# Gate columns spread over the query products, ada steps moved, and two pairs of the output projection's k tiles between the attention heads

## What was changed

The gate's column matmuls (`ada_columns(2, 1)`) become `gate_columns(h)`, two columns after each head's query product. Eight of the ada steps of the heads run before the queries' rotation on VectorE. The scores use two banks, and the third head's scores run after the values. The first two pairs of the projection's first group run after heads 4 and 5, with high parts in buffers of their own, and the groups of the projection use other banks. `ada_columns(3, ...)` moves behind the projection, with `ada_columns(4, ...)`, and the columns are read after the residual. A square root on ScalarE runs ahead of the last squares.

```diff
+    early_high = [at(f"early_high{i}", M + 8192 + 1024 * i, [1024], F32R) for i in range(2)]
...
-        S_BANK = (4, 5, 0)
+        S_BANK = (4, 5)
+        OUT_BANK = ((0, 1), (6, 7), (4, 5), (6, 7))
+        EARLY_PAIRS = 2
...
+            def gate_columns(h):
+                if h == 0:
+                    pe.wait_ge(mod_read, 2)
+                if h % 4 == 0:
+                    pe.wait_ge(ada_op, 2 * STEPS + STEPS - 1 + h // 4)
+                for c in (2 * h, 2 * h + 1):
+                    mm = pe.matmul(ps[:, 1, 2 * KT + c:2 * KT + c + 1], acc[c // 8][:, c % 8 * P:(c % 8 + 1) * P], ones[:, 0:1],
+                                   start=True, stop=True, skip_group_check=True)
+                if h % 4 == 3:
                     mm.then_inc(acc_used, 1)
...
                          lambda k: cT[:, k, :], 4).then_inc(qn_mm, 1)
+                gate_columns(h)
...
-                b = S_BANK[h % 3]
-                if h >= 3:
-                    pe.wait_ge(s_max, h - 2)
+                b = S_BANK[h % 2]
+                if h >= 2:
+                    pe.wait_ge(s_max, h - 1)
...
-            for h in range(3):
+            for h in range(2):
                 scores(h)
             pooled(3)
...
-            ada_columns(2, 1)
+            def out_pair(n, pair):
+                pe.wait_ge(w_lo, pair_no("wout", n, pair) + 1)
+                for k in (2 * pair, 2 * pair + 1):
...
+            scores(2)
             pe.wait_ge(v_out, 4)
             for h in range(HEADS):
                 turn_probs(h)
                 if h + 3 < HEADS:
                     scores(h + 3)
                 mix(h)
+                if h in (4, 5):
+                    out_pair(0, h - 4)
+            pe.wait_ge(o_out, HEADS - 1)
+            gate_rows(0, 2)
+            for n in range(4):
                 if n == 1:
-                    ada_columns(3, 0)
-            ada_columns(4, 0)
+                    pe.wait_ge(pT_out, HEADS)
+                for pair in range(8):
+                    if n or pair >= EARLY_PAIRS:
+                        out_pair(n, pair)
+            ada_columns(3, 0)
+            ada_columns(4, 1)
... ScalarE
                 if h == HEADS:
-                    weight_high("wout", 0, 0)
+                    weight_high("wout", 0, 2)
                 if h >= 2:
                     outs(h - 2)
+                if h in (4, 5):
+                    weight_high("wout", 0, h - 4)
...
+            act.activation(stat[:, 60:62], ones[:, 0:2], ACT.Sqrt)
             y_squares(3)
... VectorE
             pool_group(2, WINDOWS[2])
+            ada(8)
             dve.wait_ge(qpe_mm, 2)
...
+                if h in (6, 7):
+                    weight_low("wout", 0, h - 6)
                 if h <= HEADS:
-                    ada(4 if h < 2 else 3 if h > 6 else 2)
+                    ada(1 if h in (3, 5) else 2)
...
-                    if n == 3 and j == 5:
-                        shift_column(mod2[:, 1, :], 3, V_B3)
-                        dve.nop().then_inc(mod2_ready, 1)
...
             gated_y(3)
-            scale_column(mod2[:, 0, :], 4, V_B4, V_G2)
-            dve.nop().then_inc(mod2_ready, 1)
...
-            weight_low("wq", 0, 0)
+            shift_column(mod2[:, 1, :], 3, 0, V_B3)
+            dve.nop().then_inc(mod2_ready, 1)
+            scale_column(mod2[:, 0, :], 4, 1, V_B4, V_G2)
+            dve.nop().then_inc(mod2_ready, 1)
             dve.wait_ge(x1_sq, 1)
...
-            weight_low("wq", 0, 1)
+            weight_low("wq", 0, 0)
```

More of the change, by code:

```diff
@@ L341, in high_of @@
             cols = cols_of(kind, n)
-            return bufs[(order.index(n) * 8 + j) % len(bufs)][:, 0:2 * cols].rearrange("p (k n) -> p k n", k=2)
+            at_ = order.index(n) * 8 + j
+            if kind == "wout":
+                if at_ < EARLY_PAIRS:
+                    return early_high[at_][:, 0:2 * cols].rearrange("p (k n) -> p k n", k=2)
+                at_ -= EARLY_PAIRS
+            return bufs[at_ % len(bufs)][:, 0:2 * cols].rearrange("p (k n) -> p k n", k=2)
         def weight_parts(kind, n, k):
@@ L620, in ada_columns @@
             def ada_columns(i, bank):
-                pe.wait_ge(mod_read, i)
+                pe.wait_ge(mod_read, min(i, 3))
                 for h in range(2):
@@ L636, in ada_columns @@
                                            start=True, stop=True, skip_group_check=True)
+                    mm.then_inc(acc_used, 1)
+            def gate_columns(h):
[7 more added lines that the diff above has]
+                if h % 4 == 3:
                     mm.then_inc(acc_used, 1)
@@ L819, in _ @@
                     for tt in range(TT):
-                        if n >= 2 and k == 0:
-                            pe.wait_ge(y_out, (n - 2) * 2 + tt + 1)
-                        mm = split3(ps[:, 4 + (n % 2) * 2 + tt, :], cat_high(k)[:, tt * P:(tt + 1) * P],
+                        if n == 3 and k == 0:
+                            pe.wait_ge(y_out, 2 + tt + 1)
+                        mm = split3(ps[:, OUT_BANK[n][tt], :], cat_high(k)[:, tt * P:(tt + 1) * P],
                                     catL[:, k, tt * P:(tt + 1) * P], wh, wl, k == 0, k == KT - 1)
-                    if k % 2:
-                        mm.then_inc(w_used, 1)
-                if n == 1:
-                    ada_columns(3, 0)
-            ada_columns(4, 0)
+                mm.then_inc(w_used, 1)
+            scores(2)
+            pe.wait_ge(v_out, 4)
+            for h in range(HEADS):
+                turn_probs(h)
+                if h + 3 < HEADS:
+                    scores(h + 3)
+                mix(h)
+                if h in (4, 5):
[3 more added lines that the diff above has]
+            for n in range(4):
+                if n == 1:
+                    pe.wait_ge(pT_out, HEADS)
[4 more added lines that the diff above has]
+            ada_columns(4, 1)
             pe.wait_ge(diag2, 2)
@@ L1131, in y_squares @@
                 for tt in range(TT):
-                    b = 4 + (n % 2) * 2 + tt
+                    b = OUT_BANK[n][tt]
                     act.activation(y1[:, tt, n * W:(n + 1) * W], ps[:, b, :], ACT.Square,
@@ L1137, in _ @@
                 for j in range(8):
-                    if n or j >= 1:
+                    if n or j >= 3:
                         weight_high("wout", n, j)
                     if n == 0 and j == 3:
-                        gate_out(0, 1)
+                        gate_out(0, 2)
                     if n and j == 2:
                         y_squares(n - 1)
+            act.activation(stat[:, 60:62], ones[:, 0:2], ACT.Sqrt)
             y_squares(3)
@@ L1331, in ada @@
                         dve.wait_ge(acc_used, 2 * (i - 2) + h + 1)
+                    if k == 0 and i == 4:
+                        dve.wait_ge(w_used, pair_no("wout", 0, h) + 1)
                     if k == 0 and (i, h) == (4, 1):
@@ L1366, in gate_column, with scale_column, shift_column @@
                 dve.nop().then_inc(gcol_ready, 1)
-            def scale_column(dst, i, bias, g):
-                seq(dve.scalar_tensor_tensor(dst, part_sums(i, 0), 1.0, vcols[:, bias:bias + KT], ALU.add, ALU.add))
+            def scale_column(dst, i, bank, bias, g):
+                seq(dve.scalar_tensor_tensor(dst, part_sums(i, bank), 1.0, vcols[:, bias:bias + KT], ALU.add, ALU.add))
                 dve.nop().then_inc(mod_read, 1)
                 seq(dve.tensor_tensor(dst, dst, vcols[:, g:g + KT], ALU.mult))
-            def shift_column(dst, i, bias):
-                seq(dve.tensor_tensor(dst, part_sums(i, 0), vcols[:, bias:bias + KT], ALU.add))
+            def shift_column(dst, i, bank, bias):
+                seq(dve.tensor_tensor(dst, part_sums(i, bank), vcols[:, bias:bias + KT], ALU.add))
                 dve.nop().then_inc(mod_read, 1)
@@ L1414, in _ @@
             ada(20)
-            scale_column(mod1[:, 0, :], 0, V_B1, V_G1)
+            scale_column(mod1[:, 0, :], 0, 0, V_B1, V_G1)
             ada(24)
-            shift_column(mod1[:, 1, :], 1, V_B0)
+            shift_column(mod1[:, 1, :], 1, 0, V_B0)
             dve.wait_ge(xn_out, KT)
@@ L1522, in maxima @@
                 s = s_sb[h % 3]
-                seq(dve.scalar_tensor_tensor(s[:], ps[:, S_BANK[h % 3], 0:3 * P], SCALE, mask[:], ALU.mult, ALU.add))
+                seq(dve.scalar_tensor_tensor(s[:], ps[:, S_BANK[h % 2], 0:3 * P], SCALE, mask[:], ALU.mult, ALU.add))
                 for qb in range(TT):
@@ L1544, in _ @@
                     normalise(h - 2)
-                if h == 4:
+                if h == 2:
                     gate_column(0, 2, 1, V_B2, V_PO1)
+                if h in (6, 7):
+                    weight_low("wout", 0, h - 6)
                 if h <= HEADS:
-                    ada(4 if h < 2 else 3 if h > 6 else 2)
+                    ada(1 if h in (3, 5) else 2)
             def gated_y(n):
@@ L1552, in gated_y @@
                     dve.wait_ge(y_sq, 2 * n + tt + 1)
```

(7 more changed lines are left out.)

## What the kernel has to compute

```python
mod = silu(c) @ ada_w + ada_b                      # 2048 x 12288
shift1, scale1, gate1, shift2, scale2, gate2 = split(mod, 6)
h = rms_norm(x, pre_mix_g) * (1 + scale1) + shift1
proj = h @ w_in                                    # pooling channels | q latent | kv latent | rope key
y_pool = multiscale_pool(proj[..., :1024], ...)    # 8 k tiles of the concatenation
y_mla = mla_attention(...)                         # 8 heads, chunk mask, softmax: the other 8 k tiles
y = concatenate([y_pool, y_mla]) @ w_out           # 2048 x 2048
x = x + gate1 * rms_norm(y, post_mix_g)
h = rms_norm(x, pre_ffn_g) * (1 + scale2) + shift2
x = x + gate2 * rms_norm(peer_ffn(h, ...), post_ffn_g)   # product-key retrieval over 16384 experts
```

## The kernel as it stood

| | |
|---|---|
| runs, median (range) | 2088.74 us (2082.75 to 2096.38) |
| profiled execution, its own time | 2090.75 us |
| its span | 2088.6 us |
| mean granted TensorE clock | 0.969 of full speed |
| TensorE busy | 1905.2 us (91%) |
| VectorE busy | 1509.2 us (72%) |
| ScalarE busy | 950.2 us (45%) |

### Profiler output for the unedited kernel

The page is one execution under the profiler, slowest core; times in us unless marked ns, Lnnn a source line. Parts: engine busy times, 40 slices in busy tenths (PEclk is TensorE's granted clock), DMA queues, the critical chain, the costliest instruction groups (busy, mean ns, idle before and its releaser), DMA issues.

```text
span 2088.6 us, 34199 instructions
## 1 busy us (share of the span) xinstructions
PE 1905.2 (91%) x10307; PEld 1630.8 (78%) x10307; DVE 1509.2 (72%) x2117; ACT 950.2 (45%) x1497; POOL 680.4 (33%) x411
## 2 busy tenths in 40 slices
PE   0489979799999999999999996689999999999997
PEld 0479758699888888888888885578887888888886
DVE  6898579763788889998876769977765555455555
ACT  1043333443444444445544448854444444444443
POOL 1000020000788888889964448710000000000000
PEclk9789959899999999999999999999999999999999
DMA  9979469991566666666677762048776666666554
GB/s 391 414 304 382 177 247 374 272 241 38 141 191 188 190 189 189 190 181 181 182 191 187 185 156 86 0 151 295 277 251 183 202 204 210 232 206 200 193 191 151
DMA packets 229618, 439.09 MB, mean 210 GB/s; under 512 B 23538, under 2 KB 158144, under 8 KB 216000
## 3 DMA queue, kind: packets, MB, share of 16 engines
q1 hardware_dynamic: 225648, 416.31, 63.0%
q0 software_dynamic: 3888, 22.14, 3.1%
q10 hardware_dynamic: 32, 0.01, 0.0%
HBM read 434.12 MB, written 4.21 MB: 210 GB/s over the span
## 4 chain that ended last, share of the span: by engine, by line
PE 74%; DVE 11%; DMA 5%; issue 4%; ACT 2%; POOL 1%; SPq 1%; DVEq 1%; ACTq 0%; POOLq 0%
PE ps L887 21%; PE ps L889 11%; PE ps L937 9%; PE ps L938 9%; PE ps L940 9%; DMA raw<-in_peer_v_dram 4%; PE ps L658 4%; PE ps L660 4%; PE ps L659 4%; DVE acc L1341 3%; PE ps L653 2%; DVE hotB L1764 2%; DVE hotB L1760 1%; DVE eL L1801 1%; POOL eL L545 1%
## 5 line engine op out<-in xcount | busy, mean ns | idle before, releaser
L887 PE MATMUL ps<-h,eH 128*128 128x512 f32 x2048 | 718.3, 395 | 6.2 <-POOL eL L545 6.1
L545 POOL TENSOR_TENSOR eL<-raw,eH 128x1024 fp32r<-128x1024 f32 x224 | 552.7, 2474 | 284.4 <-ACT eH L1195 282.7
L889 PE MATMUL ps<-h,eL 128*128 128x256 f32 x2048 | 574.6, 281 | 0.0
L1801 DVE TENSOR_TENSOR eL<-raw,eH 128x1024 fp32r<-128x1024 f32 x256 | 312.9, 1224 | 298.9 <-ACT eH L1288 298.9
L887 PEld LDWEIGHTS ps<-h,eH 128*128 128x128 f32 x2048 | 384.5, 188 | 97.6 <-POOL eL L545 8.8
L1288 ACT CAST eH<-raw 128x1024 fp32r<-128x1024 f32 x256 | 269.8, 1054 | 388.8 <-PE ps L940 315.6
L1195 ACT CAST eH<-raw 128x1024 fp32r<-128x1024 f32 x256 | 269.4, 1052 | 363.0 <-PE ps L889 298.1
L937 PE MATMUL ps<-eH,aH 128*128 128x512 f32 x1024 | 399.5, 390 | 7.1 <-DVE eL L1801 7.1
L938 PE MATMUL ps<-eL,aH 128*128 128x512 f32 x1024 | 399.1, 390 | 0.0
L1718 DVE STREAM_TRANSPOSE raw<-raw 128x1024 f32<-128x1024 f32 x256 | 317.1, 1242 | 104.1 <-DMA raw<-in_peer_u_dram 97.0
L889 PEld LDWEIGHTS ps<-h,eL 128*128 128x128 f32 x2048 | 387.7, 189 | 0.0
(11 more groups left out here) (266 smaller groups left out, 2427.2 us busy)
## 6 DMA issues: line engine op xcount, KB each, us to landing
raw<-in_peer_u_dram SPq DMA_DIRECT2D x1024, 128.0 KB, 2.9
raw<-in_peer_v_dram SPq DMA_DIRECT2D x256, 512.0 KB, 4.0
ring<-in_ada_w_dram SPq DMA_DIRECT2D x40, 2048.0 KB, 18.0
ring<-in_w_out_dram SPq DMA_DIRECT2D x8, 2048.0 KB, 12.5
ring<-in_peer_wq_dram SPq DMA_DIRECT2D x32, 512.0 KB, 17.5
piece<-in_ada_w_dram POOLq DMA_DIRECT2D x13, 1024.0 KB, 6.0
ring<-in_w_in_dram SPq DMA_DIRECT2D x6, 2048.0 KB, 15.0
ring<-in_w_uq_dram SPq DMA_DIRECT2D x2, 1536.0 KB, 9.2
```

What stands on the lines that cost most here:

```text
L545: pool.tensor_tensor(by_k(eL[:, j % RING, :]), turned(raw[:, j % RAW, :]), by_k(eH[:, j % RING, :].bitcast(F32)), ALU.subtract).then_inc(u ...
L887: pe.matmul(ps[:, bank, :], eH[:, slot, k * P:(k + 1) * P], h2[:, kk].rearrange("p a t -> p (a t)"), start=kk == 0, stop=False, skip_group ...
L889: mm = pe.matmul(ps[:, bank, 0:T], eL[:, slot, k * P:(k + 1) * P], h2H[:, kk, :], start=False, stop=kk == KT - 1, skip_group_check=True)
L1801: dve.tensor_tensor(eL[:, slot, :], raw[:, slot, :], eH[:, slot, :].bitcast(F32), ALU.subtract).then_inc(v_lo, 1)
```

## Measured

Change in run time: -0.46%.

Over 20 runs of each, the kernel before takes 2091.85 us in the median (2082.75 to 2099.65) and the changed one 2081.49 us (2074.46 to 2090.20). The ratio is 0.9954, with a 95% interval from 0.9940 to 0.9967: faster by 0.46%, some 9.6 us.

The account below looks back on a forecast made before the run. TensorE was taken to bound this stretch. The terms +3 + 6 - 5.5 - 4.6 - 1.5 gave about -2.5 us, and half of a possible 4 us from the clock made it about -4.5: 2084 us, range 2075 to 2092.

Parts of the forecast that it names:

- The heads: From first transposes to projection: two pairs cost 10.9 us, idle stretches take 5, about +6; full clock might return 4, half counted.
- The start of the heads: Query products to first transposes: the first probabilities wait for the third head's scores, moved behind the values; about +3 us.
- The projection: Output projection after the heads: loses 24 matmuls, 5.5 us, and the first block of ada columns, about 4.6 us.
- The residual: After the projection: both column blocks run while TensorE waits, and the residual no longer waits for columns; about -1.5 us.

## Afterwards

### Why the prediction held, and what in it was wrong

The prediction was 2084 us (2075 to 2092), a gain of 4.7 us over the 2088.74 us it was given. The kernel took 2081.49 us and gained 9.6 us: the direction and the range hold, while the gain is about twice the forecast, and two terms of the sum were wrong. They erred to opposite sides, the heads by 5.5 us and the residual by 3.9, so that the total came as near as it did is in part luck.

**Main cause.** The largest single cause that the runs isolate is the two pairs of the output projection that run after heads 4 and 5. With them alone put back behind the heads, the kernel took 2086.36 us, a ratio of 0.9990 (0.9973 to 1.0007) to the kernel before where the changed one has 0.9954 (0.9940 to 0.9967): 0.36%, or 7.5 us of the 9.6, where the two intervals together leave some 3 to 12 us. In the traces the same step is worth 3.6 of the 8.7 us gained up to the retrieval (4.6 without a difference in the first head that lies ahead of the pairs). The other 5.2 us are there without the pairs; the move of the first block of columns is worth 1.2 of them, and the rest was not isolated. So that the pairs are more than half of the gain is not shown.

The pairs are nearly free in the heads: with them run in the heads and again behind them, the stretch from head 4 to the projection took 18.82 us, against 18.62 without any pairs, 24 matmuls for 0.2 us. Two things come together there. VectorE sets the pace of this stretch, as it is busy for 17.65 us of it with the pairs and for 17.45 without, so TensorE has idle time to fill. And the pairs bring the full clock back, without which they would not fit: an estimate for half clock is 13.45 us of TensorE's own work and 24 times 0.43 us, 23.8 us in all. No run kept the clock at half with the pairs in place, so the share of each is not measured. In the trace of before, TensorE runs at a granted clock of 0.50 through all the heads. In the changed kernel the clock rises within the first pair (matmuls start 0.43 us apart, then 0.23), and the last three heads run at 1.00.

**The heads (predicted +6, of which 2 might come back by the clock).** This step failed. It priced the pairs at half clock, 10.9 us, and let idle stretches take 5. The clock was named, but as an even chance worth 4 us. In fact the heads became 1.5 us shorter with the pairs in them (49.11 to 47.60 us). Two further things helped that the prediction didn't see. With the pairs left out the stretch from head 4 is still 1.6 us shorter than before (18.62 against 20.23). All of it lies between the transposes of heads 6 and 7 (3.41 against 5.03 us), where VectorE has two ada steps instead of three; one round earlier, where the low part of a weight took the place of the third step, nothing was gained (5.36 against 5.37). And head 2's normalising, which took 2.13 us before beside a subtraction on GpSimd, took 0.71 us. Those two are read from traces and were not isolated.

The Trainium skill, TensorE: Matmul & The Clock Gate, in its section on the HAM clock gate, says that a gate sets the array's clock by how busy the engine has lately been, at one of two levels, 1.2 and 2.4 GHz. The trace agrees in the heads: 0.50 through the sparse ones, 1.00 after the dense pair. The block of one-column matmuls is another matter, as the clock fell behind it with TensorE busy without a gap.

**The start of the heads (predicted +3).** The third head's scores behind the values delay the first transposes, where TensorE now waits 2.68 us for VectorE. The stretch grew by 1.85 us: the gate's columns cost some 3.5 us spread over the query products, against 4.5 us in one block.

**The projection (predicted -10.1).** It fell by 12.0 us. The 24 matmuls and the first block of ada columns left it as predicted (the block is 3.9 us rather than 4.6), but so did two slow starts. At the projection's beginning the first nine matmuls had run at half clock, 1.9 us, and the same happened after the block of one-column matmuls: put back, the block cost 3.91 us itself and 5.6 us in all, and in the trace of before eight matmuls behind it start 0.43 us apart. The weights did not hold it up: ScalarE waited longer for them (29.3 us against 11.9 in about 100 us), but TensorE only 1.9 us for low parts, 1.4 of them just ahead of the projection's first matmul.

**The residual (predicted -1.5).** This step failed, with the wrong sign: the stretch grew from 15.11 to 17.48 us. The prediction took the two blocks of columns as hidden behind the norm and said that the residual would no longer wait for columns. The residual itself (the scaling and the sum) doesn't: it began 3.63 us after the end of the projection instead of 5.38, about the 1.5 us of the forecast. But VectorE reads the columns ahead of the norm's sums and waited 4.86 us there. The blocks took not 9 us but 13.9, at half clock for the most part and with an idle stretch of 3.25 us inside; in the kernel that runs the pairs twice, where the idle stretch was 0.68 us, the residual took 14.64 us, less than before. With the read moved behind the norm the stretch took 13.99 us; with the first block back in the projection it took 13.36 us. So the move of the block saved 5.6 us in the projection and gave 4.1 back here; up to the retrieval it is worth 1.2 us in the traces.

The time of the whole could not resolve parts of 1 to 3 us: the retrieval behind these stages, in which nothing was changed, took from 1660.0 to 1669.9 us over six profiled executions.

### What to carry to other kernels

Dense work that has to be done anyhow, put between sparse steps, is not to be priced at the clock of the sparse stage without a second look: see which engine sets the pace there, and what clock the stage has after it, since the steps behind it can get cheaper too. Work moved "behind" a wait is only hidden if nobody on that path reads it early: look for the first reader on the other engine, and move the read together with the work. And where unchanged code varies by 10 us from execution to execution, judge parts of 3 us by the stages in the traces, which differed by up to 1.1 us here where the code was the same.

### What the runs showed of the hardware

A block of 128 one-column matmuls (3.91 us) in the middle of dense work was followed by about 3.5 us at half clock: nine matmuls 0.43 us apart, then 0.23. The engine was busy without a gap throughout, so here the clock fell with no idle time ahead of it.

Two such blocks in a row, 256 matmuls with as many weight loads, had an idle stretch inside in every trace, for which the profile shows no releaser: 3.25, 3.48 and 4.46 us after 153 matmuls, and 0.68 us after 129 in the kernel that runs 24 matmuls more ahead of them. So it lies at the same place of TensorE's instruction stream. Blocks of 128 that stood alone ran without one. The DMA engines were fully busy (share 1.06) at the time. The Trainium skill, Runtime: NRT & Kernel Launch, section on instruction fetch mechanics, says that each engine fetches its instructions by DMA in blocks while it executes the block before. The traces fit a fetch that came late: in each of the four, a packet on the DMA queue that the profile calls instruction (q8) began 2.7 to 2.8 us before TensorE went on (in the changed kernel at 395.55 us, for 398.21), whether the idle stretch lasted 0.68 us or 4.46. No run moved such a fetch, so what TensorE waited for is not shown.
